# A hybrid pooling, recurrence and conv-FFN layer: a new order of the front, an earlier halo fetch, six multiplies moved to ScalarE, fewer transferred taps

**Profiler page.** The page is one execution under the profiler, slowest core; times in us unless marked ns, Lnnn a source line. Parts: engine busy times, 40 slices in busy tenths (PEclk is TensorE's granted clock), DMA queues, the critical chain, the costliest instruction groups (busy, mean ns, idle before and its releaser), DMA issues.

```text
span 1375.0 us, 17318 instructions; the slowest of 8 cores (1356.7 to 1375.0 us)
## 1 busy us (share of the span) xinstructions
PE 1202.3 (87%) x5538; PEld 545.5 (40%) x5538; DVE 1033.9 (75%) x816; ACT 659.8 (48%) x822; POOL 239.4 (17%) x377
## 2 busy tenths in 40 slices
PE   5679999998888987699997986788876999999997
PEld 1253344343333432244543443345432444444443
DVE  0269999428898998735553999999988999999322
ACT  1472232478898998412655465343433444443100
POOL 1022222000000000100112442122221223222000
PEclk9789888799999999899998998999998999999999
DMA  9936524134444442693452545588976677766232
GB/s 230 335 91 149 111 56 114 29 95 102 132 131 127 112 103 84 140 223 124 150 152 74 110 100 120 80 139 167 138 123 124 100 130 127 125 118 104 56 114 90
DMA packets 69559, 169.39 MB, mean 123 GB/s; under 512 B 13904, under 2 KB 15328, under 8 KB 67424
## 3 DMA queue, kind: packets, MB, share of 16 engines
q0 software_dynamic: 33584, 71.32, 33.5%
q1 hardware_dynamic: 28976, 95.40, 21.0%
q10 hardware_dynamic: 6912, 1.58, 0.6%
HBM read 166.42 MB, written 34.35 MB: 146 GB/s over the span
## 4 chain that ended last, share of the span: by engine, by line
PE 56%; issue 13%; ACT 11%; DVE 9%; DMA 9%; SPq 1%; POOL 1%; ACTq 0%; DVEq 0%; POOLq 0%
PE psum L440 13%; PE psum L742 11%; PE psum L719 7%; PE psum L734 7%; DMA arena<-t1S 3%; DVE arena L1340 3%; PE psum L476 2%; DMA arena<-arena 2%; PE psum L701 2%; PE psum L595 2%; ACT arena L1042 2%; DMA arena<-halS 2%; PE psum L584 2%; PE psum L615 2%; PE psum L691 2%
## 5 line engine op out<-in xcount | busy, mean ns | idle before, releaser
L1340 DVE SCALAR_TENSOR_TENSOR arena<-arena 128x1024 f32<-128x1024 f32 x351 | 430.0, 1280 | 33.9 <-DMA arena<-arena 16.4
L440 PE MATMUL psum<-arena 128*128 128x512 bf16 x1024 | 256.6, 407 | 8.8 <-ACT arena L972 7.1
L734 PE MATMUL psum<-arena 128*128 128x512 bf16 x768 | 180.7, 390 | 38.9 <-DVE arena L1353 38.9
L719 PE MATMUL psum<-arena 128*128 128x512 bf16 x768 | 179.6, 388 | 13.8 <-ACT arena L1059 12.6
L742 PE MATMUL psum<-arena 128*128 128x512 bf16 x768 | 168.4, 379 | 0.4 <-DVE arena L1363 0.4
L440 PEld LDWEIGHTS psum<-arena 128*128 128x128 bf16 x1024 | 104.4, 103 | 144.3 <-issue 81.2
L734 PEld LDWEIGHTS psum<-arena 128*128 128x128 bf16 x768 | 75.1, 100 | 132.8 <-issue 52.3
L1056 ACT ACTIVATE arena<-psum 128x1024 f32<-128x1024 f32 x48 | 49.3, 1028 | 148.2 <-PE psum L719 97.1
L719 PEld LDWEIGHTS psum<-arena 128*128 128x128 bf16 x768 | 75.9, 101 | 108.2 <-issue 25.6
L742 PEld LDWEIGHTS psum<-arena 128*128 128x128 bf16 x768 | 75.1, 98 | 91.3 <-issue 0.9
L951 ACT ACTIVATE arena<-psum,arena 128x1024 f32<-128x1024 f32 (+1 forms) x96 | 78.7, 911 | 15.6 <-DVE arena L1238 6.0
(11 more groups left out here) (128 smaller groups left out, 1619.5 us busy)
## 6 DMA issues: line engine op xcount, KB each, us to landing
arena<-wup POOLq DMA_DIRECT2D x96, 256.0 KB, 7.6
arena<-arena POOLq DMA_DIRECT2D x33, 512.0 KB, 5.4
arena<-xtok SPq DMA_DIRECT2D x32, 512.0 KB, 17.5
arena<-wmod SPq DMA_DIRECT2D x24, 512.0 KB, 16.9
arena<-win POOLq DMA_DIRECT2D x40, 256.0 KB, 6.1
gelS<-arena SPq DMA_DIRECT2D x8, 1024.0 KB, 8.6
arena<-wmodt SPq DMA_DIRECT2D x16, 512.0 KB, 5.9
arena<-gelS SPq DMA_DIRECT2D x8, 1024.0 KB, 5.1
```

Source lines behind the costliest of these rows:

```text
L440: i = e.matmul(out, wt[:, k * 128:(k + 1) * 128], src[:, k, :], start=k == 0, stop=k == 7)
L719: m = e.matmul(rows(out, 128), wgb[u % 3][:, k * 128:(k + 1) * 128], hf4[:, t0 + 4 * p:t0 + 4 * p + 4, k, :], start=k == 0, stop=k == 7)
L734: m = e.matmul(rows(out, 128), wub[u % 3][:, k * 128:(k + 1) * 128], hf4[:, t0 + 4 * p:t0 + 4 * p + 4, k, :], start=k == 0, stop=k == 7)
L1340: e.scalar_tensor_tensor(out=rows(sums_of(u), 64), in0=gp3s[u % 3][:, dy:dy + 16, dx:dx + 64], scalar=V("ffn_conv_w", t * 24 + j), in1=row ...
```

**Old kernel.**

| What | Value |
|---|---|
| median of 2 runs | 1412.72 us (1399.16 and 1426.28) |
| profiled execution | 1376.51 us, its slowest core's span 1375.0 us |
| spans of the eight cores | 1356.7 to 1375.0 us |
| PE busy | 1202.3 us (87%) |
| DVE busy | 1033.9 us (75%) |
| ACT busy | 659.8 us (48%) |
| DMA | 169.39 MB, mean 123 GB/s |

**Task.**

```python
hx = rmsnorm(x, g_pre_mix) * (1.0 + sc1) + sh1            # x: 2048 x 1024 per core; the same for 256 context tokens
z = hx @ w_in                                             # u_pool, u_lru, u_gate, g_pool, g_lru
y_pool = pool_mixer(u_pool)                               # box means of 2, 4, 8, 16 over a 32 x 64 grid, minus u, per-group matmul
h_f, h_b = two linear scans of rglru_coeffs(conv1d(u_lru))
y_lru = (h_f + h_b) * gelu(u_gate)
mix = (sigmoid(g_pool) * (y_pool @ w_pp) + sigmoid(g_lru) * (y_lru @ w_pl)) @ w_out
x = x + ga1 * rmsnorm(mix, g_post_mix)
g, u = split((rmsnorm(x, g_pre_ffn) * (1 + sc2) + sh2) @ w_up)
g = depthwise 3x3 conv(g) + b
x = x + ga2 * rmsnorm((gelu(g) * u) @ w_down, g_post_ffn)
# sh1 .. ga2: silu(c) @ w_mod + b_mod, six vectors of 1024
```

**Modification.**

- Front: sixteen buffers for the modulation tiles, all loaded ahead of the token tiles with no wait; each pair of tiles has its own semaphore. The row `sx` is loaded last and its silu is moved behind the squares. The four first `win` loads are issued by POOL between the groups' roots. ACT's squares of the next group stand ahead of the `hidden1` of the group before; the context comes after the second pooling projection.
- Recurrence, n = 0: `cast_in(0)` stands on DVE ahead of the last difference of the pooling, the four gates on PE and ACT come ahead of the last pool mix and of `zu(1)`, and buffers are laid so that they can. The modulation tiles of DVE are five before n = 0, then 3, 2, 2, 2, 2.
- FFN: `scaled(10)` to `scaled(15)` are done by ACT behind `gate(u+2)`. The halo is loaded by `halo_in(u+3)` at the end of ACT's step u. `DT` is 22 to 47, 26 blocks. The down weights are loaded two a step in steps 7 to 18.
- Tail: output buffers of tiles 8 to 15 are swapped in parity.

```diff
-            return 1 if i > 8 and i % 2 else 0
+            return 1 if i > 7 and i % 2 == 0 else 0
-        DT = [u for u in range(12, 48) if u >= 21 or u % 3]
+        DT = list(range(22, 48))
-        COND = [[24, 25, 26], [27, 28, 29], [30, 31, 32], [33, 34, 35], [36, 37], [38, 39], [], []]
+        COND = [list(range(24, 29)), [29, 30, 31], [32, 33], [34, 35], [36, 37], [38, 39], [], []]
...
 # PE
+            project_pool("u", 1, R4)
             turn(4)
-            project_pool("u", 1, R4)
...
+            for d in R2:
+                gates(0, d, 0)
+                gates(0, d, 1)
+            e.wait_ge(*s_dev.last)
+            for p in R2:
+                for ol in R2:
+                    last_mix(p, ol)
+            zu(1)
...
 # ACT
+            for g in range(3):
+                for t in range(4 * g + 4, 4 * g + 8):
+                    square(t)
+                hidden1(g, HA[g])
+            hidden1(3, HA[3])
+            pool_in(0)
+            square(16)
+            square(17)
+            silu_row()
+            pool_in(1)
+            normed_context()
+            hidden1(4, N8)
...
-                if u >= 24:
-                    e.wait_ge(*d_hst[u % 3][u - 24])
-                    e.dma_start(out=gp3s[u % 3][:, 0, 1:65], in_=halS[u - 24]).then_inc(*d_hld[u % 3].tick(u))
+            def halo_in(u):
+                e.wait_ge(*s_tap[u - 3, 2])
+                e.wait_ge(*d_hst[u % 3][u - 24])
+                e.dma_start(out=gp3s[u % 3][:, 0, 1:65], in_=halS[u - 24]).then_inc(*d_hld[u % 3].tick(u))
...
+                    if 1 <= u < 7:
+                        scaled(9 + u)
...
+                    if 24 <= u + 3 < 48:
+                        halo_in(u + 3)
 # DVE
+                if at == 7:
+                    cast_in(0)
...
-                if 1 <= u < 7:
-                    scaled(9 + u)
 # POOL
-            for at in R4:
-                load_win(at)
...
+            norm(0)
+            load_win(0)
+            norm(1)
+            load_win(1)
+            norm(2)
+            load_win(2)
+            norm(3)
             e.wait_ge(pe_done, full["h", 3, 7])
+            load_win(3)
...
-                if 7 <= u < 25:
-                    for k in range(4 * (u - 7) // 3, 4 * (u - 6) // 3):
+                if 7 <= u < 19:
+                    for k in (2 * (u - 7), 2 * (u - 7) + 1):
 # SP
             for i in N8:
                 load_wm(i)
-            e.dma_start(out=sx, in_=crow.partition_broadcast(128)).then_inc(*d_crow.tick(0))
-            e.dma_start(out=cn1, in_=cnt_d[0:1, :].partition_broadcast(128)).then_inc(*d_cn1.tick(0))
-            load_xa(0)
             for i in range(8, 16):
                 load_wm(i)
+            load_xa(0)
+            e.dma_start(out=cn1, in_=cnt_d[0:1, :].partition_broadcast(128)).then_inc(*d_cn1.tick(0))
             for g in range(1, 5):
                 load_xa(g)
+            e.dma_start(out=sx, in_=crow.partition_broadcast(128)).then_inc(*d_crow.tick(0))
```

More of the change, by code:

```diff
@@ L271, in build_program @@
         XG = [(0, 4), (4, 4), (8, 4), (12, 4), (16, 2)]
+        HA = [(5, 6, 7), (5, 6, 7), (5, 6, 7), (0, 3, 6)]
+        HV = [[c for c in N8 if c not in HA[g]] for g in G]
         NP = [w.bit_length() - 1 for w in POOL_WINDOWS]
@@ L398, in build_program @@
         s_m = count("s_m", tl_keys)
-        s_y, s_x1, s_xn2 = [count(n, N16) for n in ("s_y", "s_x1", "s_xn2")]
+        s_y, s_x1 = [count(n, N16) for n in ("s_y", "s_x1")]
+        s_xnv = count("s_xnv", range(10))
         tap_keys = []
@@ L977, in act @@
             e.wait_ge(*s_der["hb"])
+            for d in R2:
+                gate_in(0, d, 0)
+                gate_in(0, d, 1)
+            for p in R2:
+                for ol in R2:
+                    quarter_out(0, p, ol)
+            decay(0, 0)
+            decay(0, 1)
+            padded(1)
+            sig1(0, 0)
+            squared(0, 0)
+            squared(0, 1)
+            sig1(0, 1)
             for n in N8:
@@ L1030, in square2, with scaled @@
                 e.activation(out=junk, in_=xt[i % 3], func=AF.Square, accum_out=ssq[:, 16 + i:17 + i]).then_inc(*s_sq2.tick(i))
+            def scaled(i):
+                e.wait_ge(*s_rs2[i, 1])
+                if i > 2:
+                    e.wait_ge(pe_done, full["tr", i - 3, 1])
+                e.activation(out=yn[i % 3], in_=xt[i % 3], func=AF.Identity, scale=rs[:, 16 + i:17 + i]).then_inc(*s_xna.tick(i))
             def square3(i):
@@ L1177, in dve, with cast_in @@
             hidden1(3)
+            def cast_in(n):
+                e.wait_ge(*s_xc[n, 2])
+                if n:
+                    e.wait_ge(pe_done, full["gate", n - 1, 1, 1, 2, 0])
+                e.tensor_copy(out=xcb, in_=xc).then_inc(*s_xcb.tick(n))
             for at, b in enumerate(BO):
@@ L1263, in modulate @@
                                            accum_out=modx[:, i:i + 1]).then_inc(*s_cond.tick(i))
-            cast_in(0)
             e.wait_ge(*s_silu[1])
+            for j in range(2):
+                modulate(0, j)
+            pregate(0, 0)
+            pregate(0, 1)
+            for j in range(2, 5):
+                modulate(0, j)
             for n in N8:
@@ L1479, in pool, with norm @@
             e.wait_ge(*s_mh[0])
[L1480 to L1481 removed]
             e.memset(upad, 0.0).then_inc(*s_upz.tick(0))
[L1483 removed]
+            def norm(g):
                 t0, nt = XG[g]
```

232 lines of the change are left out of this document (119 added, 113 removed).

**Predicted.** PE was taken to bound the slow core's pooling and everything from 1053 us, DVE's taps the mid-FFN. Front -21, n = 0 -4.5, multiplies -1.5 and FFN -3 make -30; 1399.2 - 30 = 1369 us, range 1336 to 1394.

**Effect.** The kernel now needs 2.5% less time.

In the session of the prediction the changed kernel took 1377.97 us, the median of 11 runs, beside 1407.62 for ten of the kernel before; the ratio is 0.975, 95% interval 0.964 to 0.986. The forecast was 1369, its range 1336 to 1394. The two medians lie some 30 us apart, but the profiled execution took 1356.24 us, where the sum on its scale said 1346.5, and the interval does not tell whether the change is worth more than 2%.

A forecast was written before the change was run, and what follows sets the result against it.

The forecast's parts named there:

- front, DVE's first sum: Front: DVE's first sum at 74.5 instead of 98.58, gaining 24 us; 21 taken, as PE gains; bounds 8 and 29.
- pooling and n = 0: Recurrence, n = 0: first scaled product at 311.5 instead of 315.99, so -4.5 us; bounds 0 and 10.
- multiplies in the loop: Recurrence loop: two n have one modulation multiply less (1.22 us), partly off the path: -1.5 us, bounds 0 and 4.
- FFN, first tap to last product: FFN steps 0 to 25: eighth taps +8.3 us, halo stalls -8.8, smaller gains; -3 us in all.
- the rounds of the groups before fit between the landings: Front: ACT's 7.4 us of squares and channel writes per group fit in 8.0 us of tile transfers.
- Rival A: Front worth half: ACT's row and PE's context keep their length, or token tiles land late; gain 17, 1382, chance 0.22.
- PE's projection at 87: Front: PE's next projection, after the context, starts at 87 instead of 107.8 us; PE gains 21.
- the 8 us named as a sign of being wrong: Front: PE idle over 8 us ahead of the context would show the forecast wrong.
- both stalls go: FFN: issuing the halo load a step earlier removes DVE's stalls of 5.09 and 3.69 us: -8.8.
- rival E: Whole kernel: only taps and down weights bear on the time, +8.3 us, 1407; chance 0.01.
- Rival D: FFN: halo's stall returns as a wait in blocks 22 to 25, seven taps paid; +8, gain 19, 1380; chance 0.07.
- Rival C: Slower by a lower clock from step 26 on: each us becomes 1.23, up to +74 less 30 gained; chance 0.05.

The follow-up runs named there:

- second session: Later timing session of e5 and e7, with the changed kernel unaltered: 1340.5 us beside 1371.1 for the kernel before, ratio 0.976.
- e6: Kernel before with only the change's front (queue order, sixteen modulation buffers, squares and roots by tile): 1358.6 us, ratio 0.991.
- e13: The words alone: kernel before with only the change's taps (transferred products from block 22) and down weights (two a step from step 7): ratio 0.997.
- e3: Changed kernel with five moves in the front, among them ACT's squares 2 and 3 ahead of its last row copy: 1335.7 and 1338.2 us.
- e11: Changed kernel without the second half of PE's row pieces for the first sixteen modulation tiles: first sum on core 1 at 79.42 instead of 86.20 us.
- e2: Changed kernel with the old order at n = 0 and the old modulation multiplies put back: 1345.5 us, ratio 0.981.
- e7: Changed kernel with seven early blocks again taking one tap as a transferred product (33 blocks), down weights still two a step: 1333.3 us, ratio 0.971.
- e12: Changed kernel with e3's front moves, a sixth modulation multiply ahead of the loop and e7's 33 blocks: 1326.4 us, ratio 0.966.
- e5: Changed kernel run again unaltered in a later session: 1340.5 us, ratio 0.976.

**Why the prediction came out as it did.**

Faster was right, and 1378.0 lies in the range. -30 us were worked out, and the medians of the second session differ by 30.6; but that sum came right by luck, through errors that cancel. e6 and e13 carry the old stages at the clock of the second session. Against e13 for the front and e6 for the rest, the terms measured:

| term | forecast | measured |
|---|---|---|
| front, DVE's first sum | -24 (taken: -21) | -14 |
| pooling and n = 0 | -4.5 | -4.3 |
| multiplies in the loop | -1.5 | -3.4 |
| FFN, first tap to last product | -3 | -6.3 |
| between the last scan and the first tap | 0 | -1.2 |
| from the last product to the end | 0 | -1.5 (94.3 to 92.8) |

The last row is not shown to be the parity of the output buffers: e13, with the old buffers, has 93.0.

**Front: the step that failed** is "the rounds of the groups before fit between the landings". It was reckoned from ACT's 7.4 us a group against 8.0 of transfer, and only the last landing was then followed. Three things stood against it. The first round starts late, at 47.55, since PE's row pieces (7.03 us for four tiles, which the working never priced) hold ACT's fourth row copy to 43.05 and two squares stand behind it; e3 and e11 both get back 3.3 to 3.5 us by that. A round takes 8.0 to 9.4 us, not less than a landing, so the late start is never made up. And the tiles themselves come later than 59: ACT waits for one at 64.24 in e3. From the last root on the working holds: 71.86 to 84.67 is 12.8 us, where it had root and scaling to first sum in some 14. The front so came out between the 21 taken and the lower bound of 8. Rival A named ACT's row of squares and copies, and that row is where the late start shows; but what holds it is PE's row pieces, which A did not name, and A's 17 us in all did not come.

**PE for the slow core.** The 21 us rested on PE's projection at 87. It stood at 96.93, 10.9 us earlier than before. PE waits 3.46 us there for the context, less than the 8 us named as a sign of being wrong. In the second session, where DVE bounds the pooling, DVE's 14 us count.

**n = 0:** sized right, 4.3 us against 4.5. The multiplies were undersized: the working charged 1.22 us for each of two instructions, partly hidden, and left out that the third multiply of an n also waits for its tile (1.5 and 0.9 us for n = 2 and 3 in e2).

**FFN: the right sign from wrong parts.** The eighth taps cost 7.8 us by the stages of e7, 7.2 timed, where 8.3 were charged. But "both stalls go" by the halo's earlier issue was wrong as a cause: with the halo late, the words alone leave 2.9 of 12.9 us of transfer waits, and the halo move is worth 2.8 us in stages in the changed kernel, not 8.8. The reckoning counted the words as pure cost and the down weights as hidden, while the words also remove most of the same stalls; e13 keeps the time of the kernel before where rival E had 0.6% more. Rival D was half right: the seven taps are paid for and are a loss, but nothing of the stall came back at blocks 22 to 25. The flights above speak for the down weights as the part that helps. What e7 shows is that with the early halo the change of the taps is a loss.

**Where the first session lost it.** There the slowest core gained 1375.0 - 1354.6 = 20.4 us, not 30. The profiled execution of before, 1376.5, lies 5.4 over the 1371.1 of the second session, that of the changed kernel, 1356.2, 15.7 over 1340.5: by these, the lower clock took some 10 us more from the changed kernel. The stages show where: 9.2 in the pooling and 7.2 at n = 0 of the mean core, against 2 at n = 0 before (46.8 for 44.8). Rival C named the clock but at another place, from step 26 on, where it was 0.99 to 1.00. Its 1.23 us for each one goes with a level of 0.81, which no row ahead of it shows; with core 4's 0.79 it would have been 1.25. The claims of the last part: DVE's steps of 9.84, PE's saturation from step 26, no wait of tap 0 for the halo and no DVE stall over 1 us near step 25 came true (the next one on core 1 is in step 29); the first sum near 74, the last transposes near 65 (they are at 75.99) and the first scaled product 25 us earlier did not: it is 14.3 earlier, at 301.66 for 315.99:

```profile
301.66 2.56 DVE L1292 TENSOR_TENSOR arena<-arena 128x2304 f32<-128x2304 f32 x1 [1.23 <-ACT arena L1007]
...
970.85 9.84 DVE L1412 SCALAR_TENSOR_TENSOR arena<-arena 128x1024 f32<-128x1024 f32 x8
...
1056.61 3.68 DVE L1412 SCALAR_TENSOR_TENSOR arena<-arena 128x1024 f32<-128x1024 f32 x3 [2.96 <-DMA arena<-arena]
```

The last of these lines, at the first tap of block 29, is a wait for the transfer that the working put next in line behind the halo; PE bounds by then.

**What to carry to other kernels.**

Follow the first round of a pipeline as closely as the last: a late first round whose period is no shorter than the landings stays late to the end. Two parts of a change that cure the same stall must not be priced one by one; run each alone, since here the half that costs DVE time turned out to be unneeded once the other was in. Before a stall is put down to one transfer's issue, look at what flies beside it: here a small load of 2.6 to 3.1 us took 7.4 to 9.5 beside the weights. A small multiply in a tight loop can cost its tile's wait too, and cost nothing that shows where the engine idled ahead of the loop.

**What the runs showed of the hardware.**

The granted clock often moved by pairs of cores. In the first session of the changed kernel, between 245 and 320 us, cores 0 and 1 have 0.93, 2 and 3 have 0.81, 6 and 7 have 0.81, and 4 and 5 have 0.93 and 0.91; in the kernel before, cores 0 and 1 have 0.87 there and no other is under 0.98. In e11, between 900 and 1050 us, cores 4 and 5 have 0.80 and the other six 0.97. In one timed run of e12 cores 4 to 7 had a mean of 0.81 and the others 0.96 to 0.97. The Trainium skill, TensorE: Matmul & The Clock Gate, section Seeing it yourself, has the level of 13/16 for a whole die; the level agrees with 0.81, the scope with that run of e12 and not with the pairs. The changed kernel in the second session had 0.964 to 0.966 on every core, and from 1053 to 1278 us all eight cores had PE busy 221.9 to 224.4 of 225 us at 0.99 to 1.00. What decides the level stays open.

A float32 matmul of two output rows and 512 columns appears as two records: there are 16 of them in 7.03 us for the eight pieces of four tiles, 0.88 us a piece.

The halo's 32 KB took 2.6 to 3.1 us in e5, where the load is issued early, 4.4 to 6.9 with the words alone and 7.4 to 9.5 in e6, where a down weight of 256 KB flies beside it (blocks 24 to 26, means of the cores).
